# Block attention outputs by channels, with the gate projected as channel pairs

### Which function is being tuned?

```python
    proj = h @ w_in
    gdn_qkv, gdn_z, gdn_b, gdn_a, moba_qkv, moba_z, gate_a, gate_b = jnp.split(proj, offsets, axis=-1)
...
    u_a = oa @ w_branch_a

    qb, kb, vb = jnp.split(moba_qkv, 3, axis=-1)
    to_mh = lambda t: t.reshape(B, S, MOBA_HEADS, MOBA_HEAD_DIM)
    ob = moba_attention(to_mh(qb), to_mh(kb), to_mh(vb)).astype(h.dtype)
    ob = ob * jax.nn.silu(moba_z)
    u_b = ob @ w_branch_b

    merged = jax.nn.sigmoid(gate_a) * u_a + jax.nn.sigmoid(gate_b) * u_b
    return merged @ w_out
```

### What was edited?

The product with the values now has the values stationary and the transposed probabilities moving, so its output has channels on the partitions. The output's transposes go. The division by the denominator moves ahead of the transposes of the probabilities, on VectorE, and these and the product with the values come one tick later. The gate has to lie by channels too, so its projection takes the form of channel pairs: ScalarE copies the second half of the accumulator, VectorE adds the first and multiplies by the row of inverse norms, and ScalarE applies Silu one tick later. The product with the gate reads the accumulator straight, ScalarE copies it into the high part and VectorE subtracts for the low part.

```diff
@@ groups @@
     for h in range(2):
-        out.append(Group(("mz", h), "w_in", mz + h * COLS, "h1"))
+        pairs(("mz", h), mz + h * COLS)
@@ plan @@
-        at(END[("mz", h)] + 1, "mz_out", h)
-    s = max(base, END[("mz", 1)] + 2)
+        for s in range(2):
+            at(END[("mz", h, s)] + 1, "mz_out", h, s)
+            at(END[("mz", h, s)] + 2, "mz_silu", h, s)
+    s = max(base, END[("mz", 1, 1)] + 2)
     for h in range(2):
         for t in range(NT):
             for n in range(5):
-                at(s + n, "att", "m", h, t, n)
-            at(s + 5, "flip", "ob", h, t)
+                at(s + n + (n > 2), "att", "m", h, t, n)
+            at(s + 3, "att_scale", h, t)
+            at(s + 5, "ob_parts", h, t)
             s += 4
@@ ScalarE @@
-            def mz_out(h):
-                a = acc_of(END[("mz", h)])
-                act.wait_ge(*used.after(END[("mz", h)]))
-                for t in range(NT):
-                    i = act.activation(mzs[:, t, quad(h)], a[:, t].rearrange("p (i c) -> p i c", c=P), ACT.Silu,
-                                       scale=r1[:, t:t + 1])
-                i.then_inc(*act_did.event("mz", h))
+            def mz_out(h, s):
+                c = END[("mz", h, s)]
+                act.wait_ge(*used.after(c))
+                act.activation(mzs[:, two(h, s)], pairs_of(c)[:, :, 1], ACT.Copy).then_inc(
+                    *act_did.event("half", "mz", h, s))
+
+            def mz_silu(h, s):
+                act.wait_ge(*dve_did.after("mz_out", h, s))
+                z = mzs[:, two(h, s)]
+                act.activation(z, z, ACT.Silu).then_inc(*act_did.event("mz", h, s))
+
+            def ob_parts(h, t):
+                act.wait_ge(*dve_did.after("ob_t", h, t))
+                act.activation(ob_hi[:, quad(h), t * P:(t + 1) * P], att_o[:].rearrange("p (i c) -> p i c", c=P),
+                               ACT.Copy).then_inc(*flip_hi.event("ob", h, t))
@@ VectorE @@
+            def mz_out(h, s):
+                to = mzs[:, two(h, s)]
+                sum_pairs(to, ("mz", h, s), ("mz_sum", h, s))
+                dve.tensor_tensor(to, to, over_heads(r1_row[:], 2), ALU.mult).then_inc(*dve_did.event("mz_out", h, s))
+
+            def att_scale(h, t):
+
+                k = (t + 1) * P
+                dve.wait_ge(*act_did.after("exp", "m", h, t))
+                link(dve.reciprocal(rden[:, 0:QUAD], den[:, 0:QUAD]))
+                p = att_s[:, 0:QUAD * k].rearrange("p (i c) -> p i c", c=k)
+                dve.tensor_tensor(p, p, over_cols(rden[:, 0:QUAD], k), ALU.mult).then_inc(
+                    *dve_did.event("att_scale", h, t))
+
+            def ob_parts(h, t):
+                o = att_o[:].rearrange("p (i c) -> p i c", c=P)
+                at = (slice(None), quad(h), slice(t * P, (t + 1) * P))
+                dve.wait_ge(*flip_hi.after("ob", h, t))
+                dve.tensor_tensor(ob_lo[at], o, ob_hi[at].bitcast(F32), ALU.subtract).then_inc(
+                    *flip_lo.event("ob", h, t))
@@ VectorE, att @@
+                if n == 4 and kind == "m":
+                    dve.wait_ge(*pe_did.after("att", kind, h, t, 4))
...
+                    dve.tensor_tensor(att_o[:].rearrange("p (i c) -> p i c", c=P),
+                                      aux[:, 2].rearrange("p (i c) -> p i c", c=P),
+                                      mzs[:, quad(h), t * P:(t + 1) * P], ALU.mult).then_inc(*dve_did.event("ob_t", h, t))
+                    return
...
-                        link(dve.tensor_tensor(to, o, over_cols(r), ALU.mult))
-                        dve.wait_ge(*act_did.after("mz", h))
-                        dve.tensor_tensor(to, to, mzs[:, t, quad(h)], ALU.mult).then_inc(*flip_source.event("ob", h, t))
-                        return
@@ TensorE, flip @@
-                elif name == "ob":
-                    s = att_o[:]
@@ TensorE, att @@
                 elif n == 3:
...
+                    if kind == "m":
+                        pe.wait_ge(*dve_did.after("att_scale", h, t))
...
                                 v = m_v[:, b, h * QUAD + i] if kind == "m" else v2["v" + kind][:, b, h]
-                                last = pe.matmul(aux[:, 2, i * P:(i + 1) * P], att_p[:, b, i * P:(i + 1) * P], v,
-                                                 start=b == 0, stop=b == t)
+                                p = att_p[:, b, i * P:(i + 1) * P]
+                                left, right = (v, p) if kind == "m" else (p, v)
+                                last = pe.matmul(aux[:, 2, i * P:(i + 1) * P], left, right, start=b == 0, stop=b == t)
```

More of the change, by code:

```diff
@@ L551, in build @@
         norm_col = arena("norm_col", [P, KT], F32, 72)
-        mzs = arena("mzs", [P, NT, HEADS, P], F32, 56)
+        mzs = arena("mzs", [P, HEADS, SEQ], F32, 56)
         m_t = {"q": arena("mq_t", [P, HEADS, SEQ], F32, 64), "k": arena("mk_t", [P, HEADS, SEQ], F32, 72)}
@@ L656, in flip_bank @@
         def flip_bank(name, n, t):
-            return {"oa": 3 * t, "ob": 3, "y": t}.get(name, (2 * n + t) % AUX)
+            return {"oa": 3 * t, "y": t}.get(name, (2 * n + t) % AUX)
         def att_bank(kind):
@@ L1376, in _ @@
                      "delta": delta, "delta_norm": delta_norm, "z_out": z_out,
-                     "m_v": m_v_, "mz_out": mz_out, "att": att, "flip": flip,
+                     "m_v": m_v_, "mz_out": mz_out, "mz_silu": mz_silu, "ob_parts": ob_parts, "att": att, "flip": flip,
                      "gate_out": gate_out, "y_out": y_out, "head_gates": head_gates,
@@ L1689, in att @@
                                       ALU.mult).then_inc(*dve_did.event("max", kind, h, t))
+                if n == 4 and kind == "m":
+                    dve.wait_ge(*pe_did.after("att", kind, h, t, 4))
+                    if att_before[(kind, h, t)]:
+                        dve.wait_ge(*flip_hi.after("ob", *att_before[(kind, h, t)][2:4]))
+                    for s_ in range(2):
+                        dve.wait_ge(*act_did.after("mz", h, s_))
+                    dve.tensor_tensor(att_o[:].rearrange("p (i c) -> p i c", c=P),
+                                      aux[:, 2].rearrange("p (i c) -> p i c", c=P),
+                                      mzs[:, quad(h), t * P:(t + 1) * P], ALU.mult).then_inc(*dve_did.event("ob_t", h, t))
+                    return
                 if n == 4:
@@ L1939, in _ @@
                      "gcum": gcum_, "r1_row": r1_row_, "raw_out": raw_out, "m_out": m_out, "conv": conv,
+                     "mz_out": mz_out, "att_scale": att_scale, "ob_parts": ob_parts,
                      "token_out": token_out, "v_tap": v_tap, "v_out": v_out, "gu": gu,
@@ L1985, in _ @@
                 acc_readers[("z", h)] = (act_did, "z", h)
-                acc_readers[("mz", h)] = (act_did, "mz", h)
+                for s in range(2):
+                    acc_readers[("mz", h, s)] = (dve_did, "mz_sum", h, s)
                 acc_readers[("za", h)] = (act_did, "z2", h)
@@ L2094, in flip @@
                     take(b, (flip_hi, name, n, t), (flip_lo, name, n, t))
-                pe.wait_ge(*flip_source.after(name, *((n, t) if name == "ob" else (n,))))
+                pe.wait_ge(*flip_source.after(name, n))
                 if name == "oa":
                     s = k_tok[:, t, quad(n)].rearrange("p i c -> p (i c)")
-                elif name == "ob":
-                    s = att_o[:]
                 elif name == "merged":
@@ L2310, in att @@
                 elif n == 4:
-                    take(2, (flip_source, "ob", h, t) if kind == "m" else (dve_did, "att", kind, h, t))
+                    take(2, (dve_did, "ob_t", h, t) if kind == "m" else (dve_did, "att", kind, h, t))
                     pe.wait_ge(*act_did.after("att_p", kind, h, t))
```

### Where does the old version spend its time?

One profiled execution on the slowest core, in us unless ns is written; L12 is line 12 of the kernel. 1 busy time (PEld: TensorE's weight loads), 2 busy tenths in 40 slices (PEclk: granted clock), 3 DMA queues, 4 the chain that ended last, 5 costly groups with the idle time before them and its releaser, 6 DMA issues.

```text
span 1202.6 us, 15952 instructions
## 1 busy us (share of the span) xinstructions
PE 1191.9 (99%) x6274; PEld 990.8 (82%) x6274; DVE 752.8 (63%) x989; ACT 609.0 (51%) x893; POOL 109.2 (9%) x149
## 2 busy tenths in 40 slices
PE   9999999999999999999999999999999999999997
PEld 7888888888888888888888888888777778888885
DVE  5766966766575666556454554686665656676654
ACT  6655554554333455544434444564446547555443
POOL 0002020249700010000000000000000000000000
PEclk9999999999999999999999999999999999999999
DMA  8858767576654454565666586666657456454862
GB/s 293 259 172 249 211 194 211 148 208 189 197 154 123 141 175 140 172 189 167 217 187 190 196 293 193 192 195 207 217 165 238 158 174 194 124 158 146 298 199 93
DMA packets 143418, 229.24 MB, mean 191 GB/s; under 512 B 12594, under 2 KB 59378, under 8 KB 142320
## 3 DMA queue, kind: packets, MB, share of 16 engines
q1 hardware_dynamic: 139904, 214.59, 57.6%
q0 software_dynamic: 3120, 12.57, 3.3%
q10 hardware_dynamic: 320, 1.06, 0.2%
HBM read 220.35 MB, written 4.72 MB: 187 GB/s over the span
## 4 chain that ended last, share of the span: by engine, by line
PE 97%; ACT 1%; DVE 1%; DMA 1%; issue 0%; SPq 0%; POOLq 0%; POOL 0%; ACTq 0%
PE acc L2085 69%; PE acc L2075 10%; PE acc L2077 5%; PE aux L1966 3%; PE acc L2026 2%; PE aux L2301 1%; PE aux L2329 1%; PE aux L2049 1%; PE aux L2190 1%; PE aux L2294 1%; DMA x_in<-in_x 1%; PE aux L2322 1%; PE acc L2443 0%; ACT hi_w L1007 0%; PE aux L2140 0%; DVE h_both L1780 0%
## 5 line engine op out<-in xcount | busy, mean ns | idle before, releaser
L1403 DVE TENSOR_TENSOR lo_w<-raw_w,hi_w 128x1024 fp32r<-128x1024 f32 (+1 forms) x379 | 463.8, 1230 | 326.6 <-ACT hi_w L1007 324.7
L2085 PE MATMUL acc<-hi_w,h_both 128*128 128x512 f32 (+1 forms) x1736 | 556.1, 392 | 0.4 <-DVE h_both L1780 0.4
L1007 ACT ACTIVATE hi_w<-raw_w 128x1024 fp32r<-128x1024 f32 (+1 forms) x379 | 393.7, 1053 | 282.3 <-PE acc L2085 186.4
L2085 PEld LDWEIGHTS acc<-hi_w,h_both 128*128 128x128 f32 x1736 | 324.2, 188 | 70.7 <-issue 4.9
L2085 PE MATMUL acc<-lo_w,h_both 128*128 128x512 f32 (+1 forms) x868 | 335.3, 386 | 0.0
L2085 PEld LDWEIGHTS acc<-lo_w,h_both 128*128 128x128 f32 x868 | 163.3, 188 | 29.7
L2075 PE MATMUL acc<-h_both,hi_w 128*128 128x512 f32 x512 | 181.3, 399 | 0.0
L2077 PE MATMUL acc<-h_both,lo_w 128*128 128x256 f32 x512 | 143.5, 280 | 0.0
L2075 PEld LDWEIGHTS acc<-h_both,hi_w 128*128 128x128 f32 x512 | 96.2, 188 | 23.5
L2077 PEld LDWEIGHTS acc<-h_both,lo_w 128*128 128x128 f32 x512 | 96.6, 189 | 0.1
L2085 PE MATMUL acc<-hi_w,m_hi 128*128 128x512 f32 x224 | 87.7, 391 | 0.0
(11 more groups left out here) (362 smaller groups left out, 1184.5 us busy)
## 6 DMA issues: line engine op xcount, KB each, us to landing
raw_w<-in_w_in SPq DMA_DIRECT2D x279, 512.0 KB, 3.9
raw_w<-in_w_out SPq DMA_DIRECT2D x64, 512.0 KB, 4.6
raw_w<-in_w_branch_a SPq DMA_DIRECT2D x16, 512.0 KB, 4.9
raw_w<-in_w_branch_b SPq DMA_DIRECT2D x16, 512.0 KB, 4.8
raw_w<-in_cmp_k_w SPq DMA_DIRECT2D x8, 512.0 KB, 6.6
raw_w<-in_cmp_v_w SPq DMA_DIRECT2D x8, 512.0 KB, 6.8
x_in<-in_x SPq DMA_DIRECT2D x8, 256.0 KB, 7.7
v_rows<-in_conv_w SPq DMA_DIRECT2D x8, 256.0 KB, 5.3
```

What stands on the lines that cost most here:

```text
L1007: act.activation(piece_flat(hi_w[slot], no), piece_flat(raw_w[no % RAW_SLOTS], no), ACT.Copy).then_inc(*hi_ready.event(no))
L1403: dve.tensor_tensor(piece_flat(lo_w[slot], no), piece_flat(raw_w[no % RAW_SLOTS], no), piece_flat(hi_w[slot], no).bitcast(F32), ALU.subtra ...
L2085: i = pe.matmul(to[:, t, 0:group.cols], x[at], w[:, k], start=first and k == 0 and m == 0, stop=last and k == n - 1 and m == 2)
```

### How fast was the old version?

| | |
|---|---|
| time, median of 3 runs | 1204.17 us (1204.04 to 1204.17) |
| profiled execution, time | 1204.44 us |
| profiled execution, span of the core | 1202.6 us |
| TensorE matmul busy | 1191.9 us (99% of the span) |
| VectorE busy | 752.8 us (63%) |
| ScalarE busy | 609.0 us (51%) |
| mean busy share of the DMA, moved | 57.6% for the weights' queue, 191 GB/s in all |
| granted clock of TensorE, mean | 0.999 |

### What was predicted before the run?

TensorE was taken to bound the kernel where the change acts, busy for all 72.00 us of the block attention's stretch. 1204.2 us minus 1.8 for transposes plus 1.0 for the gate gave 1203.4 us, range 1201.8 to 1205.6.

### What happened to the run time?

New time over old: 1.0015, so close to no change.

The changed kernel takes 1206.16 us (median of 20 runs, 1205.74 to 1207.57) beside 1204.26 us of before in the same sessions (20 runs). The ratio is 1.0015, with a 95% interval of 1.0009 to 1.0021: it is slower by 1.9 us, a small difference but clear of the noise. The profiled execution has a span of 1203.9 us; that of before had 1202.6 us.

A forecast was written before the change was run, and what follows sets the result against it.

The forecast's parts named there:

- The transposes of the output: Block attention, TensorE: four groups of four transposes of the attention output go, 0.44 us each, saving 1.8 us.
- The gate as channel pairs: Gate projection, TensorE: 128 matmuls for 96 in each half; 0.11 us on 16 pieces, 1.8 us, taken as 1.0 us.
- VectorE's and ScalarE's new work: Gate and block attention: sum, product, moved scaling on VectorE, a copy on ScalarE; off the path, both have room.
- The way in which it might end slower: Gate's copy, sum, product, Silu queued among delta rule waits hold up weight splits; TensorE idles: 1207.5 us, slower 0.12.
- Swapping the operands of the products with the values: Block attention, TensorE: products of values and probabilities keep their count and 128 columns, so the swap should be free.
- merging transposes of the probabilities with the next scores: Block attention, TensorE: putting both in one slot gains nothing that the forecast could see.

### Why was the prediction wrong?

The prediction was 1203.4 us, no change, with a range up to 1205.6; the time is 1206.16 us. The main cause of the outcome is that TensorE, which never waited in the block attention before, now loses 2.5 us there, 1.9 of them in one place: at the transposes of the probabilities of the second half of heads, first tile, for VectorE's new division. The forecast had 1.8 us saved and 1.0 us spent; these 2.5 us stood in it at nothing. With them the sum is 1.7 us slower, beside 1.76 by the chains and 1.9 by the times. With the division moved one tick earlier in VectorE's queue and nothing else altered the kernel took 1203.92 us, 2.2 us less.

- The transposes of the output, forecast to save 1.8 us: right. With the division moved early, the block attention took 62.92 us instead of 64.32, and a remaining loss of 0.36 us makes that 1.76.
- The gate as channel pairs, forecast to cost 1.0 us: right in size, in part by luck. With it alone the gate's stretch took 1.00 us more, and the kernel 1205.25 us beside 1204.32. The forecast had taken 1.8 us (0.11 on each of 16 pieces, from 2.72 and 2.83 us) and cut it to 1.0 because the difference looks smaller where small work is mixed in. The runs do not show that reason: in a run of the gate's pieces with no small matmul among them a piece took 2.77 us, 0.05 more than with tokens stationary at the same place, and between small matmuls the gate's steps run at either pace (in the changed kernel's timeline six of them took 2.12 us from 387.69 and 2.08 us from 391.40, which is 2.83 and 2.77 for eight).
- VectorE's and ScalarE's new work, called off the path because "both have room", and so priced at nothing: this is the step that failed. Room was judged by busy shares (VectorE 45.02 of 72.00 us). The shares were right, and did not matter: VectorE was idle for 2.7 us just ahead of the split behind which the division stood. What counted was when the division could start: behind a weight split, whose other half ScalarE makes only after the exponentials, themselves behind a copy that waits for VectorE and a table load of 1.28 us. In the kernel before, the transposes needed only the exponentials; the change put an in-order step between the two, behind work that was not needed for it.
- The way in which it might end slower was named as waits in an engine's queue, but in the wrong place: at the gate's copy, sum, product and Silu, among the waits of the delta rule. With the new gate alone no such wait appeared, and the time of 1207.5 us given for it was built on another sum.
- Swapping the operands of the products with the values, forecast to be free, and merging transposes of the probabilities with the next scores, forecast to gain nothing: both right. From the first of 16 products to the next matmul it is 1.70 us in both kernels (491.76 to 493.46 before, 496.23 to 497.93 after), and the two places that hold transposes, scores and products at the first tile take 3.99 us together before and 3.98 after.

The new block attention alone, with the old gate, took 1205.31 us and shows the same wait of 1.8 us, so the wait is not brought on by the pairs. That the table load and the sigmoid ahead of it are why this one tile of four suffers is read from the chain; no run took them away.

### What carries over to other kernels?

A step that moves from behind a matmul to ahead of it has joined the path of that matmul; look up what stands ahead of it in its engine's queue, and what that waits for in turn, before counting its engine's idle time as room. Where an engine goes through its steps in order, put a step that feeds the bottleneck engine where its input is done, ahead of work that has ticks to spare: here one tick in the plan was worth 2.2 us. An order that helps one tile can hurt another: with the product with the gate moved ahead of the next tile's mask and maximum, one wait fell from 1.76 to 0.55 us, two others of over 1 us came in, and the kernel took 1206.67 us.

### What did the runs show of the hardware?

Changing ScalarE's table cost 1.30 us in all: the work ahead of it ended at 472.34, the load began at 472.35 and the first exponential at 473.65. The Trainium skill, "ScalarE: Activation LUTs", section "What ACT_TABLE_LOAD costs", gives about 1.28 us for the load and about 1.38 us more for a drain; the first figure agrees with the row of 1.28 us, and the second does not appear between these rows.

The same matmuls run at slightly different distances in different stretches at a granted clock of 1.00: eight steps of a 512-column and a 256-column matmul took 2.83 us from 290.17 in the kernel before and 2.77 us from 396.12 in the changed one, with no other matmul among them in either place. What makes the difference was not tried.
